# Attention logits in three float32r products of split queries and keys

## What was changed

Queries and keys of both attentions are held as a float32r high part (in `qT` and `kcT`, written by ScalarE) and a low part (`dq_low` and `kc_low`, which VectorE makes by subtracting the high part from the exact value). Each logits product becomes three that accumulate in PSUM: high by high, high by low, low by high. The banks of dq, mq, kc0 and kc1 are now released by VectorE after its subtraction, not by ScalarE after its copy. The keys of moba, scaled by VectorE, go into a part of `stage` first; `stage` loses one of its three parts.

```diff
--- before.py
+++ after.py
@@ -237,7 +237,9 @@
 
         early = ExitStack()
         x0 = sb("x0", [P, TT, D], stack=early)
-        stage = sb("stage", [P, 3, TT, 512], stack=early)
+        stage = sb("stage", [P, 2, TT, 512], stack=early)
+        dq_low = sb("dq_low", [P, H, S], F32R, stack=early)
+        kc_low = sb("kc_low", [P, H, S], F32R, stack=early)
         ikn = sb("ikn", [P, TT, P], stack=early)
         ikc = sb("ikc", [P, TT, DI], stack=early)
         iws = sb("iws", [P, TT, NI], stack=early)
@@ -253,8 +255,9 @@
         qp = sb("qp", [P, H, S], stack=early)
         near = sb("near", [P, H * TT, STRIP], stack=early)
         tri = sb("tri", [P, H, TW], stack=early)
-        qT = sb("qT", [P, H, S], stack=early)
-        kcT = sb("kcT", [P, H, S], stack=early)
+        qT = sb("qT", [P, H, S], F32R, stack=early)
+        kcT = sb("kcT", [P, H, S], F32R, stack=early)
+        mk_all = stage[:, 0].rearrange("p t (a s) -> p (t a) s", s=S)
         vc = sb("vc", [P, TT, HW], stack=early)
         mv = sb("mv", [P, TT, HW], stack=early)
 
@@ -322,7 +325,7 @@
         rel_spread, rel_stored, bias_loaded = sem("rel_spread"), sem("rel_stored"), sem("bias_loaded")
         act_step, dve_step, pool_step = sem("act_step"), sem("dve_step"), sem("pool_step")
         names = """
-            ckv_high ckv_low ckv_ready down_mean down_root root_placed first_weighed left_weighed last_full left_scaled first_columns down_rstd down_squares exp_done fT_high final_ready
+            dq_high kc_high mk_high mk_low ckv_high ckv_low ckv_ready down_mean down_root root_placed first_weighed left_weighed last_full left_scaled first_columns down_rstd down_squares exp_done fT_high final_ready
             gates_ready h2_high h2_input h2_rstd hT_high hg_sig ik_ready ik_rstd ik_squares
             lat_rstd lat_squares lb_delta level_built logits_max mT_high merged o_rstd o_squares
             o_sums one_exp out_mean out_rstd out_squares out_sums prob_ready relu_used score_ready
@@ -671,8 +674,12 @@
             ps = wait_job(act, "row1")
             did(act.activation(row1[:], ps[:, 0:S], ACT.Copy), *job_read("row1"))
             high_until(17)
-            copy_block("dq", qT)
-            copy_jobs(["kc0", "kc1"], lambda i: flat(kcT, i))
+            for i in range(2):
+                ps = wait_block(act, "dq", i)
+                did(act.activation(flat(qT, i), ps[:, 0:512], ACT.Copy), s["dq_high"], i + 1)
+            for i in range(2):
+                ps = wait_job(act, f"kc{i}")
+                did(act.activation(flat(kcT, i), ps[:, 0:512], ACT.Copy), s["kc_high"], i + 1)
             high_until(18)
             copy_jobs(["vc0", "vc1"], lambda i: vc[:, i, :])
             for i in range(6):
@@ -749,7 +756,9 @@
 
             tokens("hi", hv, LAST_UNIT["hi"] + 5)
             high_until(LAST_UNIT["mq"] + 5)
-            copy_block("mq", qT)
+            for i in range(2):
+                ps = wait_block(act, "mq", i)
+                did(act.activation(flat(qT, i), ps[:, 0:512], ACT.Copy), s["dq_high"], i + 3)
             high_until(35)
             exps(0)
             high_until(37)
@@ -758,6 +767,9 @@
             probT_copy("d")
             tokens("mv", mv, LAST_UNIT["mv"] + 5)
             spread_near()
+            for i in range(2):
+                act.wait_ge(*block_read("mk", i))
+                did(act.activation(flat(kcT, i), flat(mk_all, i), ACT.Copy), s["mk_high"], i + 1)
             high_until(44)
             y_high(["dO0", "dO1"], 2, 0)
             high_until(45)
@@ -1020,6 +1032,19 @@
                     did(dve.tensor_scalar(ikn[:, t, c * DI:(c + 1) * DI], ikc[:, t], stat(IK_RS + t), None, ALU.mult),
                         s["ik_ready"], 2 * t + c + 1)
             low_until(16)
+
+            def query_low(name, n):
+
+                for i in range(2):
+                    ps = wait_block(dve, name, i)
+                    dve.wait_ge(s["dq_high"], n + i + 1)
+                    did(dve.tensor_tensor(flat(dq_low, i), ps[:, 0:512], flat(qT, i).bitcast(F32), ALU.subtract), *block_read(name, i))
+
+            query_low("dq", 0)
+            for i in range(2):
+                ps = wait_job(dve, f"kc{i}")
+                dve.wait_ge(s["kc_high"], i + 1)
+                did(dve.tensor_tensor(flat(kc_low, i), ps[:, 0:512], flat(kcT, i).bitcast(F32), ALU.subtract), *job_read(f"kc{i}"))
             ps = wait_job(dve, "ikT")
             did(dve.tensor_scalar(ikT[:], ps[:, 0:S], col("ik_w"), col("ik_b"), ALU.mult, ALU.add), *job_read("ikT"))
             low_until(19)
@@ -1160,7 +1185,8 @@
             low_until(35)
             invert_sums(0)
             low_until(37)
-            by_token("mk", lambda t: flat(kcT, t))
+            query_low("mq", 2)
+            by_token("mk", lambda t: flat(mk_all, t))
             level(4)
             low_until(39)
             level(5)
@@ -1168,6 +1194,9 @@
             level(6)
             low_until(42)
             y_low(["dO0", "dO1"], 2, 0)
+            for i in range(2):
+                dve.wait_ge(s["mk_high"], i + 1)
+                did(dve.tensor_tensor(flat(kc_low, i), flat(mk_all, i), flat(kcT, i).bitcast(F32), ALU.subtract), s["mk_low"], i + 1)
             ps = wait_job(dve, "L128")
             did(dve.tensor_copy(tri3[:, :, P:2 * P], heads(ps[:])), *job_read("L128"))
             low_until(44)
@@ -1748,7 +1777,10 @@
                     for k in range(H if i == 0 else 2):
                         h = k if i == 0 else 2 * (i - 1) + k
                         t, w = (0, P) if i == 0 else (1, S)
-                        ins = pe.matmul(ps[:, k * w:(k + 1) * w], qT[:, h, t * P:(t + 1) * P], kcT[:, h, 0:w], start=True, stop=True)
+                        at = slice(t * P, (t + 1) * P)
+                        pe.matmul(ps[:, k * w:(k + 1) * w], qT[:, h, at], kcT[:, h, 0:w], start=True, stop=False)
+                        pe.matmul(ps[:, k * w:(k + 1) * w], qT[:, h, at], kc_low[:, h, 0:w], start=False, stop=False)
+                        ins = pe.matmul(ps[:, k * w:(k + 1) * w], dq_low[:, h, at], kcT[:, h, 0:w], start=False, stop=True)
                     end(f"{kind}l{i}", ins)
 
             def prob_transposes(kind):
@@ -1830,7 +1862,7 @@
             end("L128", ins)
             units(41)
             after_block(pe, "mq")
-            after_block(pe, "mk")
+            pe.wait_ge(s["mk_low"], 2)
             logits("m")
             units(43)
             after_job(pe, "L128")
```

## The program it belongs to

```python
# moba: one block of 256 keys, so every query sees its own block
l_own = jnp.einsum('bqhd,bkhd->bqhk', qc, k_own).astype(f32) * scale
l_own = l_own + rel_table[rel_bucket(dist_own)].astype(f32).transpose(0, 2, 1)
l_own = jnp.where((dist_own >= 0)[:, None, :], l_own, NEG_BIG)
p = jax.nn.softmax(l_own, axis=-1).astype(v.dtype)

# dsa: queries against keys made from the latent, on the kept positions only
q_abs = jnp.einsum('bshd,rhd->bshr', q, w_uk)
logits = jnp.einsum('bqhr,bqkr->bqhk', qa, c_sel).astype(f32) * scale
logits = logits + rel_table[rel_bucket(dist)].astype(f32).transpose(0, 1, 3, 2)
logits = jnp.where((dist >= 0)[:, :, None, :], logits, NEG_BIG)
p = jax.nn.softmax(logits, axis=-1).astype(c_kv.dtype)
```

## Where the time went without the edit

| | |
|---|---|
| median of 3 runs | 459.08 us (459.04 to 459.2) |
| profiled execution, time | 459.52 us |
| profiled execution, span | 457.8 us |
| TensorE busy | 449.7 us, 98% |
| VectorE busy | 312.7 us, 68% |
| ScalarE busy | 246.4 us, 54% |
| GpSimd busy | 59.0 us, 13% |
| mean granted TensorE clock | 0.998 |
| chain that ended last | PE 95%, ACT 1%, DVE 1%, DMA 1%, issue 1% |

### Profiler output for the unedited kernel

The page is one execution under the profiler, slowest core; times in us unless marked ns, Lnnn a source line. Parts: engine busy times, 40 slices in busy tenths (PEclk is TensorE's granted clock), DMA queues, the critical chain, the costliest instruction groups (busy, mean ns, idle before and its releaser), DMA issues.

```text
span 457.8 us, 9074 instructions
## 1 busy us (share of the span) xinstructions
PE 449.7 (98%) x3822; PEld 422.8 (92%) x3822; DVE 312.7 (68%) x417; ACT 246.4 (54%) x361; POOL 59.0 (13%) x81
## 2 busy tenths in 40 slices
PE   8989999999999999999999999999999999999995
PEld 8989998999789999999999888999999999888884
DVE  4568699999728767596559886876565565743533
ACT  6668477337476857444453463854444544443511
POOL 2621002466630100000000000000000000000001
PEclk9999999999999999999999999999999999999999
DMA  8998656544534454668666555656666566765202
GB/s 279 366 338 229 181 182 190 172 131 156 165 115 138 139 181 137 190 187 328 212 194 188 181 177 164 211 185 186 190 195 204 195 192 188 252 197 186 90 1 92
DMA packets 40472, 85.62 MB, mean 187 GB/s; under 512 B 4464, under 2 KB 7024, under 8 KB 40432
## 3 DMA queue, kind: packets, MB, share of 16 engines
q1 hardware_dynamic: 39424, 83.73, 58.3%
q10 hardware_dynamic: 1008, 1.31, 0.8%
HBM read 83.79 MB, written 1.25 MB: 186 GB/s over the span
## 4 chain that ended last, share of the span: by engine, by line
PE 95%; ACT 1%; DVE 1%; DMA 1%; issue 1%; ACTq 0%; POOLq 0%; POOL 0%
PE bank L1581 58%; PE bank L1587 26%; PE bank L1554 2%; PE bank L1651 1%; PE bank L1751 1%; PE bank L1606 1%; DMA x<-x_in 1%; PE bank L1763 1%; PE bank L1791 1%; PE bank L1738 1%; PE bank L1718 1%; PE bank L1709 1%; DVE wl L912 1%; PE bank L1615 1%; ACT wh L577 0%
## 5 line engine op out<-in xcount | busy, mean ns | idle before, releaser
L912 DVE TENSOR_TENSOR wl<-raw,wh 128x1024 fp32r<-128x1024 f32 (+1 forms) x150 | 186.4, 1273 | 32.7 <-ACT wh L577 32.7
L577 ACT ACTIVATE wh<-raw 128x1024 fp32r<-128x1024 f32 (+1 forms) x150 | 154.6, 1048 | 98.1 <-PE bank L1581 70.8
L1581 PE MATMUL bank<-hTh,wh 128*128 128x256 f32 x688 | 192.2, 279 | 1.2 <-DVE wl L912 1.2
L1581 PE MATMUL bank<-hTh,wl 128*128 128x256 f32 x688 | 190.1, 276 | 0.0
L1581 PE MATMUL bank<-hTl,wh 128*128 128x256 f32 x688 | 190.1, 276 | 0.0
L1581 PEld LDWEIGHTS bank<-hTh,wh 128*128 128x128 f32 x688 | 129.2, 188 | 2.6 <-DVE wl L912 1.4
L1581 PEld LDWEIGHTS bank<-hTh,wl 128*128 128x128 f32 x688 | 129.2, 188 | 0.2
L1581 PEld LDWEIGHTS bank<-hTl,wh 128*128 128x128 f32 x688 | 129.2, 188 | 0.0
L1587 PE MATMUL bank<-wh,hTh 128*128 128x512 f32 (+1 forms) x80 | 31.1, 388 | 0.0
L1587 PE MATMUL bank<-wh,hTl 128*128 128x512 f32 (+1 forms) x80 | 30.0, 375 | 0.0
L1587 PE MATMUL bank<-wl,hTh 128*128 128x512 f32 (+1 forms) x80 | 30.0, 375 | 0.0
(11 more groups left out here) (253 smaller groups left out, 576.5 us busy)
## 6 DMA issues: line engine op xcount, KB each, us to landing
raw<-w_stream SPq DMA_DIRECT2D x146, 512.0 KB, 4.0
raw<-w_stream SPq DMA_DIRECT2D x8, 256.0 KB, 4.8
bias<-bias_scratch SPq DMA_DIRECT2D x8, 128.0 KB, 5.1
x<-x_in SPq DMA_DIRECT2D x1, 1024.0 KB, 5.9
x<-x_in SPq DMA_DIRECT2D x3, 256.0 KB, 4.7
post<-post_mix ACTq DMA_DIRECT2D x1, 512.0 KB, 8.0
fg<-pre_ffn SPq DMA_DIRECT2D x1, 512.0 KB, 6.8
post<-post_ffn SPq DMA_DIRECT2D x1, 512.0 KB, 4.3
```

The source lines that it names most:

```text
L577: did(act.activation(place(wh, u % SPLIT, u), place(raw, u % RING, u), ACT.Copy), high_done, u + 1 - EARLY)
L912: did(dve.tensor_tensor(place(wl, u % RING, u), place(raw, u % RING, u), place(wh, u % SPLIT, u).bitcast(F32), ALU.subtract), low_done, u ...
L1581: ins = pe.matmul(bank[bk][:, i * S:(i + 1) * S], w_[:, k, h * P:(h + 1) * P], x_[:, kt, :], start=first, stop=final, skip_group_check=True)
```

## Forecast, written ahead of the run

TensorE was taken to bound the kernel; waits of 0.9 and 3.9 us made 4.8 us at mv, and the second logits block added -0.5 or +1.4: 463.4 or 465.3 us. Forecast 463.9 us, between 461.5 and 467.5.

## Timing with the edit

New time over old: 1.0155, so slower.

The changed kernel takes 466.29 us (median of 4 runs, 466.12 to 466.96) against 459.14 us before (4 runs, 459.04 to 459.61): ratio 1.0155, 95% interval 1.0141 to 1.0168. It is slower by 7.15 us. The span of the profiled execution went from 457.8 to 464.4 us. These 6.6 us can be followed in the trace: 4.9 up to the start of mv, 1.6 in mv's first unit and 0.1 in the second block of logits.

A forecast was written before the change was run, and what follows sets the result against it.

The forecast's parts named there:

- TensorE bounds the kernel: Whole kernel: TensorE is busy in 98% of the span, so only its logits cost and its bank waits count.
- The bank of kc0: At the ikT transposes: VectorE's third new subtraction frees it near 46.1 us, wanted at 45.13; TensorE waits about 0.9 us.
- mq's bank: At mv: VectorE frees it at 114.4 us, TensorE wants it at 110.48; a wait of about 3.9 us.
- the first wait: At the ikT transposes: TensorE waits about 0.9 us for VectorE to release the bank of kc0.
- slides by the first wait: VectorE's nearly gapless chain from the indexer on moves later by 0.9 us, making 4.8 us at mv.
- The loss at mv: At the start of mv: 0.9 + 3.9 = 4.8 us, whatever the first logits block gained.
- A block of logits: Each logits block: 2.1 us, saving 0.5, or 4.0 us, losing 1.4, depending on the 128-wide float32r product; before, 2.62.
- An idle TensorE might lose granted clock: On TensorE, for a while when idle: pulls the range upward; no size given.

## Afterwards

### Why the prediction was right, and what it sized wrongly

The main cause of the 7.15 us is where VectorE releases the PSUM banks of mq, the queries of moba. The exact queries must stay in the bank until VectorE has subtracted their high part, and that subtraction stands in VectorE's program behind the weight split of unit 37 (its subtraction that makes the low part of that unit's weights). TensorE came to mv, the product that takes the same bank next, at 111.8 us and stood until 115.36: 3.6 us of wait. Behind it mv's first unit of weights took 4.38 us instead of 2.75, 1.4 of these 1.6 us because the granted clock of the idle TensorE had fallen to 0.50, 1.2 GHz. With the two subtractions for mq moved ahead of the split of unit 34, and nothing else changed, the kernel took 460.44 us instead of 466.29.

- *TensorE bounds the kernel, so only its products and its waits count.* Right. VectorE's four added subtractions in each branch (about 2.6 us) and ScalarE's two added copies showed nowhere else: with both release points moved early and all the work kept, the time was 459.40 us, 1.0013 of the kernel before (0.9999 to 1.0026).
- *The bank of kc0, half of dsa's keys, comes free late, at 46.1 us, and costs 0.9 us.* Right. TensorE's wait was 0.9 us, ended by the third new subtraction, and the transposes that take the bank started at 45.97 instead of 45.13. They also took 0.41 us in place of 0.22, which the sum lacked. Moving these subtractions ahead of one weight split took off another 1.04 us (460.44 to 459.40).
- *mq's bank comes free at 114.4 us or the first wait later, and mv starts 4.8 us late.* Right to 0.1 us in the sum: it started at 115.36 instead of 110.48, 4.88 us late. The parts differ: TensorE came to mv 1.27 us late, not 0.9, and waited 3.6 us, not 3.9. It could be read from the kernel before because every piece was there: the reader of the bank is new, its place in the reader's program is in the diff, and the timeline shows when the engine gets to that place (splits ending at 113.78) and when the bank is wanted. That ScalarE released mq's banks at 97.8 misread a row, which is the start of its second copy; the copy ended at 98.4, still long before 110.48.
- *VectorE, nearly without gaps, slides by the first wait.* Not in that way. VectorE was 1.1 us late at 102.47 and level with the kernel before at 103.72, since one instruction took 1.21 us instead of 2.30 (in the kernel before it started just behind one of GpSimd's, here just ahead of it). It was late again by 0.6 us at 108.88, when it took a result that TensorE had ended just then, and by 0.8 us at the subtraction for mq (114.53 against 113.70). In the run with 16 useless fp32 products put into TensorE's wait the instruction took 2.33 us and VectorE stayed late (104.61 where this kernel and the one before had 103.72), and mv started at 115.38 all the same. So the start of mv came out right by either way, but the slide as forecast was not the way taken in the changed kernel.
- *The loss at mv is the same whatever the first logits block costs.* Not so in general. With the narrow products cut in two, the block grew by 1.34 us and mv's start moved from 115.36 to 116.84. VectorE takes the result of a level of the recurrence from TensorE at 108.88 in the changed kernel, with nearly no idle time ahead; with TensorE delayed further it waited there for 1.15 us. The forecast was near because the real block grew only by 0.13 us.
- *A block of logits takes 2.1 or 4.0 us instead of 2.62.* Both sizes missed: 2.75 us. The 128-wide float32r product was put at half a 256-wide one (0.058 us) or at the fp32 one (0.22). It costs 0.11 us, as much as the 256-wide, and a 64-wide one costs 0.11 too. So narrowing a float32r product with 128 columns of weights below 256 gives next to nothing back here. Three 128-wide ones (0.33) cost more than the one fp32 product (0.22) that they replace, while three 256-wide ones (0.35) cost less than the fp32 one (0.43; both fp32 costs are those of the attention's values in the kernel before, a pair of passes each). With four of each width a block gains and loses about the same. The Trainium skill, "TensorE: Matmul & The Clock Gate", section "LDWEIGHTS (loading the stationary operand)", gives a weight load as columns / 1.2 ns, which makes an estimate of 0.107 us for 128 columns. The trace agrees in size, with starts 0.11 us apart, though its record of one such weight load is 0.19 us long. That the weight load is what sets this least time was not shown, since no run changed the weights' width.
- *An idle TensorE might lose granted clock.* This was named as what pulls the range up, and left out of the sum. It is the largest part of the 2.4 us between 463.9 and 466.29. mv's first unit took 4.38 us instead of 2.75, 1.6 us more, and with 16 useless fp32 products in the wait it took 3.00; so 1.4 us are the clock and 0.25 us are not. The whole kernel took 464.69 us with them, 1.60 less by the medians. The Trainium skill, "TensorE: Matmul & The Clock Gate", section "What's actually happening", says that the throttled clock is the engine's default and that activity releases it, 1.2 GHz idle. The trace agrees: 0.50 after 3.6 us of idle time, 1.00 behind the same wait when it was filled.

The runs share out the 7.15 us, as steps between medians that add up of themselves: 0.26 is left with both groups of subtractions early (459.40 against 459.14), 1.04 is kc0's late bank, and 5.85 is mq's late bank with its clock. The trace counts separately and comes to the same: mv starts 4.88 us late, its first unit is 1.63 us longer and the second block of logits 0.14, together 6.65 of the span's 6.6 us. The forecast had 4.8 us for the waits and between -0.5 and +1.4 for the second block; the waits were right in sum, and the 1.6 us behind the second wait were missing.

### What to carry to other kernels

When a result in PSUM gets a second reader, ask where that reader's instruction stands in its engine's program, when the engine gets there, and who wants the bank next: the place of two subtractions of 0.6 us cost 5.85 us here, and TensorE no longer waited for them once they were moved. If a wait of this length (3.6 us) on the bounding matrix engine can't be avoided, count the low clock behind it as well (1.4 us here), or fill it. Three float32r products in place of an fp32 one paid off at 256 wide (0.35 against 0.43 us) and cost more at 128 wide (0.33 against 0.22).

### What the hardware showed beyond what was expected

- A float32r product with 128 columns of weights took 0.11 us at 64 and 128 columns of moving data and 0.12 at 256.
- Of two instructions of VectorE and GpSimd that ran side by side the one that started first, if only by 0.03 to 0.11 us, took the short time. With GpSimd first it took 1.28 to 1.33 us and VectorE 2.30 to 2.33 (the kernel before, and the runs with mq's subtractions early, with both groups early and with the wait filled); with VectorE first, in the changed kernel, VectorE took 1.21 and GpSimd 2.30. Nothing was run to test this.
- An idle stretch of 3.6 us dropped the granted clock from 1.00 to 0.50, while behind the 0.9 us that TensorE waited for kc0's bank, in the same execution, the granted clock stayed at 1.00 (windows from 45 to 49 us). How long the clock stays low varied: it was back within mv's first unit in the changed kernel (4.38 us) and not in the one with its narrow products cut in two, behind the same 3.6 us of waiting (5.46 us).
